# A decoder layer with a mixture of experts: the tail after the last expert put into another order

## The chip, the cores and the metric

The kernel runs on one core of a Trainium2 chip, as one launch. The metric is the device time of the launch in microseconds (us). All times of the trace are us from the start of the profiled execution's span. Engines: PE is TensorE (matmuls; PEld its weight loads), DVE is VectorE, ACT is ScalarE, POOL is GpSimd, SP is SyncE, which here only issues DMAs; SPq is its sequencer.

## The reference, cut to what matters

One layer on 512 tokens of width 2048, all in fp32: a mixer (state-space heads and sparse attention), a LayerNorm, then top-2 routing over 32 experts, a gated per-layer embedding and a second LayerNorm.

```python
h = layer_norm(ALPHA * h + mix, ln1_g[i], ln1_b[i])
ffn = grouped_moe(h, router_w, router_b, w_gate[i], w_up[i], w_down[i])
ple = jax.nn.sigmoid(h @ ple_gate_w[i]) * (p[i] @ ple_w[i])
h = layer_norm(ALPHA * h + ffn + ple, ln2_g[i], ln2_b[i])
```

Only the end of this is touched by the change: summing each token's two expert results, weighted by their gates, into the residual, and the last LayerNorm, `(x - mean) * rsqrt(var + eps) * g + b`, whose result is stored.

## The kernel before, in words

After the mixer the kernel works off the 32 experts in order, each on a block of 64 slots (`CAP`). SP streams each expert's weights into `gu` (gate and up) and `dn` (down); PE computes hidden, gated and down products; ACT evicts the down product into one of two `y_out` buffers; POOL scatters the rows to `scr.yt` in DRAM, one row for each token and choice. If an expert had more tokens than 64, further blocks ("beyond the capacity") are worked off at run time: their number is in `over_info`, each engine loads it into a register (`blocks_beyond`) and skips the code of `If(over > 0)` where it is 0.

Each engine has a program of its own, written out by hand in `expert_programs` (`of_sync`, `of_tensor`, `of_scalar`, `of_vector`, `of_gpsimd`), and the order of the lines is the order of its queue; semaphores tie the queues together. The tail after the last expert works on four tiles of 128 tokens (t = 0 to 3), whose residual lies in `res` (the tile `h`, 128x2048 each):

- SP (L1764 to L1779) loads, once the scatters have landed, the results `y[0][t]` and `y[1][t]` from `scr.yt` into the space of `gu`, 1 MB each, and between tile 1 and tile 2 the two norm rows g and b (`norm_rows` in `keep.gain`, 1 MB each, one row spread over all partitions). Then come SP's `If` and the four stores of the result.
- PE (L1868 to L1876) multiplies for each t a diagonal of gates with `y[1][t]` (L1875) and adds the rows of the last expert, which never go through DRAM, out of `y_out[1]` (`spread_rows`, L1706). The sum stands in one half of PSUM, `t_wide[:, t % 2]`, so tile t waits for the addition (`summed`) of tile t - 2.
- DVE: `add(0, t)` (L2022) adds `y[0][t]`, weighted, to `res`; `add_spread(t)` (L2028) adds PE's half of PSUM, after which `summed` rises. After all four, and DVE's `If`, comes `scale(t)` for each t: L2054 (a 128x1 operation), L2057 (minus mean, times g; in t = 0 behind `norm_here`), L2060 (reciprocal), L2063 (times 1/sigma, plus b), after which `finished` rises and SP stores the tile (L1799).
- ACT (L1964 to L1972) computes for each t the sum (L1965), the mean (L1967) and the squares (L1969), then waits for L2054 of that t and takes the square root (L1972). So it starts on tile t + 1 only after DVE has begun `scale(t)`.

In the kernel before the blocks beyond the capacity come last on every engine, after the four additions, and use `summed`, `spreader` and `y_out[1]`:

Of the kernel before, what the change touches and what calls it, by code (L numbers as in the profile page):

```python
# [1573 lines left out]
def expert_programs(k, w_gate, w_up, w_down, ple_w, ple_gate_w, ln_g, ln_b, scr, keep, out):  # L1574
# [94 lines left out]
    def y_columns(i, b):  # L1669
        return y_out[i][:, b * PW:(b + 1) * PW]  # L1670
# [8 lines left out]

    match, rows_of, spreader, weigh = (keep.hT[:, n, :] for n in range(4))  # L1680
    by_slot = (P, 2 * TT, CAP)
# [19 lines left out]

    def spread_rows(pe, t, first=True):
        for q in range(4):
            half, b = q // 2, q % 2
            own = slice(half * CAP, (half + 1) * CAP)
            last = pe.matmul(t_wide[:, t % 2, q * PW:(q + 1) * PW], spreader[own, t * P:(t + 1) * P], y_out[1][own, b * PW:(b + 1) * PW],  # L1706
                             start=first, stop=True)
        return last

    def match_rows(dve, before, steps):  # L1710

        dve.tensor_scalar(keep.from_block, before, -float(CAP * (N_EXP if before is keep.slots else 1)), None, ALU.add).then_inc(match_step, 1)
        dve.wait_ge(match_step, steps + 1)
        eq = match.rearrange("p (r c) -> p r c", c=CAP)
        dve.tensor_tensor(eq, keep.from_block.unsqueeze(2).broadcast_to(by_slot), keep.places.unsqueeze(1).broadcast_to(by_slot),
                          ALU.is_equal).then_inc(match_step, 1)
        dve.wait_ge(match_step, steps + 2)
        gates = keep.gate[:].rearrange("p n t -> p (n t)")
        dve.tensor_tensor(eq, eq, gates.unsqueeze(2).broadcast_to(by_slot), ALU.mult).then_inc(match_step, 1)
        dve.wait_ge(match_step, steps + 3)  # L1720
        twice = (P, TT, 2, CAP)
        dve.tensor_tensor(rows_of.rearrange("p (t h c) -> p t h c", t=TT, h=2), eq[:, 0:TT].unsqueeze(2).broadcast_to(twice),
                          eq[:, TT:2 * TT].unsqueeze(2).broadcast_to(twice), ALU.add).then_inc(rows_ready, 1)

    def blocks_beyond(eng):
        return eng.value_load(keep.over_info[0:1, 0:1], min_val=0, max_val=MAX_OVER)

    def of_sync(sp):
# [31 lines left out]
        for i in range(1, TT):  # L1760
            gate_and_up(N_EXP - TT + i)
            down_weights(N_EXP - TT + i)

        def results(n, t):  # L1764
            sp.dma_start(y[n][:, t, :], scr.yt[n * SEQ + t * P:n * SEQ + (t + 1) * P, :]).then_inc(y_here[t], 16)
# [7 lines left out]
        for n in range(2):  # L1773
            results(n, 1)
        sp.wait_ge(emb_used, N_EXP)
        for n, v in enumerate((ln_g, ln_b)):
            sp.dma_start(norm_rows[:, n, :], v.broadcast_to((P, D))).then_inc(norm_here, 16)
        for t in range(2, TT):
            for n in range(2):  # L1779
                results(n, t)  # L1780

        over = blocks_beyond(sp)
        with sp.If(over > 0):
            sp.wait_ge(summed, TT)
            with sp.Fori(0, over) as b:

                sp.wait_ge(ov_down, DN_BANKS * b + 1)
                e = sp.value_load(keep.over_info[0:1, bass.ds(b + 1, 1)], min_val=0, max_val=N_EXP - 1)
                for j in range(GU_CHUNKS):
                    for side, v in enumerate((w_gate, w_up)):  # L1790
                        sp.dma_start(gu[j][:, side], v[0, bass.ds(e, 1), j * KG * P:(j + 1) * KG * P, :]
                                     .rearrange("a (p k) n -> p (a k) n", p=P)).then_inc(ov_here, 16)
                for j in range(DN_CHUNKS):
                    sp.dma_start(dn[j][:], w_down[0, bass.ds(e, 1), j * FC * P:(j + 1) * FC * P, :]
                                 .rearrange("a (p f) n -> p (a f) n", p=P)).then_inc(ov_here, 16)

        for t in range(TT):
            sp.wait_ge(finished, t + 1)
            sp.dma_start(out[0, t * P:(t + 1) * P, :], res[:, t, :]).then_inc(out_stored, 16)  # L1799
        sp.wait_ge(out_stored, 16 * TT)  # L1800

    def of_tensor(pe):
# [66 lines left out]
        pe.wait_ge(y_out_ready, DN_BANKS * (N_EXP + 1))  # L1869
        for t in range(TT):  # L1870
            if t >= 2:
                pe.wait_ge(summed, t - 1)
            pe.wait_ge(y_here[t], 32)
            for q in range(4):
                pe.matmul(t_wide[:, t % 2, q * PW:(q + 1) * PW], weigh[:, t * P:(t + 1) * P], y[1][:, t, q * PW:(q + 1) * PW],  # L1875
                          start=True, stop=False)  # L1876
            spread_rows(pe, t, first=False).then_inc(spread, 1)
        with pe.If(over > 0):
            pe.wait_ge(summed, TT)
            pe.sem_inc(ov_down, 1)  # L1880
            with pe.Fori(0, over) as b:
                pe.wait_ge(summed, TT * (b + 1))
                pe.wait_ge(ov_x, 16 * (b + 1))
# [20 lines left out]
                for t in range(TT):  # L1904
                    if t >= 2:
                        pe.wait_ge(summed, TT * (b + 1) + t - 1)
                    spread_rows(pe, t).then_inc(spread, 1)

    def of_scalar(act):
# [37 lines left out]
        turn_of(TURNS - 1)  # L1947
        with act.If(over > 0):
            with act.Fori(0, over) as b:
                act.wait_ge(ov_turned, 2 * b + 2)  # L1950
# [5 lines left out]
                act.wait_ge(rows_turned, b + 2)  # L1956
                act.activation(spreader, gate_bank, ACT.Copy).then_inc(spreader_ready, 1)
                for c in range(DN_BANKS):
                    act.wait_ge(ov_down, 1 + DN_BANKS * b + c + 1)
                    act.activation(y_columns(1, c), down[c][:], ACT.Copy).then_inc(ov_y_out, 1)  # L1960
                act.wait_ge(summed, TT * (b + 2))

# [11 lines left out]
    def of_vector(dve):  # L1974
# [50 lines left out]

        def add_spread(t, before):
            dve.wait_ge(spread, t + 1 if before is None else TT * (before + 1) + t + 1)
            dve.tensor_tensor(res[:, t, :], t_wide[:, t % 2, :], res[:, t, :], ALU.add).then_inc(summed, 1)  # L2028

        add(0, 0, 1)  # L2030
        add(0, 1, 2)
        add_spread(0, None)
        add(0, 2, 3)
        add_spread(1, None)
        add(0, 3, 4)
        add_spread(2, None)
        add_spread(3, None)
        with dve.If(over > 0):
            with dve.Fori(0, over) as b:
                dve.wait_ge(ov_down, DN_BANKS * b + 1)  # L2040
# [8 lines left out]
                for t in range(TT):  # L2049
                    add_spread(t, b)  # L2050
# [180 lines left out]
```

## Time and profile before

| what | value |
|---|---|
| median of 3 runs (lowest, highest) | 2035.91 us (2033.04, 2038.95) |
| the profiled execution: its own time, its span | 2040.69 us, 2038.7 us |
| PE busy | 1922.3 us, 94% |
| DVE busy | 623.8 us, 31% |
| ACT busy | 510.9 us, 25% |
| chain that ended last | DMA 31%, PE 31%, DVE 2%, ACT 1% |

The chain is the work that was followed back from the end of the span: at each step what released it. Up to about 1960 us it goes through the experts' weight loads and matmuls, which the change leaves as they are. What the change moves lies in the last 80 us, so the views to read are those of this stretch: the timeline by engine, the waits, the landing times of the loads, and the granted TensorE clock.

### The profile page before, as it was taken

To read this page: it belongs to the slowest core of one execution; us is meant where nothing else is said; L and a number is where in the kernel's file an instruction comes from. 1 tells how busy PE (TensorE), PEld (TensorE's weight loads), DVE (VectorE), ACT (ScalarE), POOL (GpSimd) and SP (SyncE) were. 2 spreads that over 40 slices of the span, in tenths; PEclk is the share of its full clock that TensorE was granted. 3 is DMA by queue.
4 is the path that set the end of the run, shared out by engine and by line. 5 is a ranking of instruction groups with operands and counts; after the bars stand their busy time and mean duration, and the time that the engine had idled before them with its cause. 6 is when DMAs were issued, how large, how long until landed. Compare 5 with 4: busy or idle time off the path is not lost.

```text
span 2038.7 us, 23716 instructions
## 1 busy us (share of the span) xinstructions
PE 1922.3 (94%) x9147; PEld 1213.6 (60%) x9147; DVE 623.8 (31%) x1141; ACT 510.9 (25%) x961; POOL 118.6 (6%) x146
## 2 busy tenths in 40 slices
PE   7999999999999899997999999989999899998994
PEld 6777777877788777786544535444444445354441
DVE  3223335873655175845101101010110101010116
ACT  3222233132333454234111111111111111011113
POOL 0000000000000000000000000000000000000000
PEclk9999999999999999998999999999999999999997
DMA  6233332423333532527999999999999999999994
GB/s 243 104 114 114 113 113 103 154 83 113 134 113 124 203 139 73 181 95 295 381 415 427 427 417 427 417 427 427 416 428 418 424 427 414 427 424 419 424 417 181
DMA packets 114274, 570.75 MB, mean 280 GB/s; under 512 B 18306, under 2 KB 37422, under 8 KB 86318
## 3 DMA queue, kind: packets, MB, share of 16 engines
q1 hardware_dynamic: 97006, 528.05, 64.2%
q0 software_dynamic: 14400, 34.63, 4.6%
q10 hardware_dynamic: 2816, 7.37, 1.0%
q8 instruction: 33, 0.54, 0.1%
q14 instruction: 19, 0.16, 0.0%
HBM read 547.95 MB, written 38.83 MB: 288 GB/s over the span
## 4 chain that ended last, share of the span: by engine, by line
DMA 31%; PE 31%; DVE 2%; ACT 1%; SPq 1%; issue 1%; POOLq 0%; ACTq 0%
DMA gu<-in_w_up 29%; PE mwide L1621 14%; PE obank L1028 8%; PE mwide L1636 2%; PE mwide L1815 2%; DMA gu<-scratch_yt 1%; DMA xbc<-scratch_xbcT 1%; PE mwide L1875 1%; SPq L1735 0%; DVE h L2063 0%; DVE h L2057 0%; PE mwide L1612 0%; PE obank L1065 0%; PE obank L1082 0%; PE obank L1153 0%
## 5 line engine op out<-in xcount | busy, mean ns | idle before, releaser
L1621 PE MATMUL mwide<-gu,xT 128*64 128x512 f32 x2048 | 464.1, 608 | 47.5 <-DMA gu<-in_w_up 44.3
L1621 PEld LDWEIGHTS mwide<-gu,xT 128*64 128x64 f32 x2048 | 147.3, 140 | 359.6 <-issue 284.4
L319 PE MATMUL bank<-xhi,whi 128*128 128x512 f32 x704 | 283.2, 402 | 6.1 <-issue 5.1
L319 PE MATMUL bank<-xlo,whi 128*128 128x512 f32 x704 | 275.8, 392 | 0.0
L319 PE MATMUL bank<-xhi,wlo 128*128 128x512 f32 x704 | 275.2, 391 | 0.0
L1636 PE MATMUL mwide<-dn,hid_sb 128*64 128x512 f32 x1024 | 226.8, 595 | 1.4 <-DVE hid_sb L2005 1.4
L1815 PE MATMUL mwide<-gain,hT 128*128 128x256 f32 x992 | 219.2, 379 | 0.0
L1815 PEld LDWEIGHTS mwide<-gain,hT 128*128 128x128 f32 x992 | 186.4, 190 | 24.0
L573 DVE TENSOR_TENSOR wlo<-raw,whi 128x2048 fp32r<-128x2048 f32 x53 | 121.5, 2292 | 178.9 <-ACT whi L431 178.7
L1642 DVE COPY token<-slot_token 128x1 int32 (+1 forms) x31 | 4.8, 154 | 539.4 <-PE mwide L1612 539.4
L319 PEld LDWEIGHTS bank<-xhi,whi 128*128 128x128 f32 x704 | 132.9, 189 | 45.7 <-issue 19.5
L1636 PEld LDWEIGHTS mwide<-dn,hid_sb 128*64 128x64 f32 x1024 | 70.7, 137 | 139.8 <-issue 138.2
L319 PEld LDWEIGHTS bank<-xlo,whi 128*128 128x128 f32 x704 | 132.7, 189 | 28.9
L319 PEld LDWEIGHTS bank<-xhi,wlo 128*128 128x128 f32 x704 | 133.0, 189 | 25.6
L431 ACT ACTIVATE whi<-raw 128x2048 fp32r<-128x2048 f32 x53 | 101.5, 1914 | 167.4 <-PE bank L319 113.6
L1921 ACT ACTIVATE both_sb<-mwide 128x512 f32<-128x512 f32 x32 | 19.1, 598 | 486.5 <-PE mwide L1621 486.5
L1941 ACT ACTIVATE y_out<-mwide 128x512 f32<-128x512 f32 x64 | 38.3, 598 | 221.2 <-PE mwide L1636 221.2
L1665 ACT ACTIVATE xT<-mwide,x_gain 128x64 f32<-128x64 f32 x256 | 79.4, 417 | 16.3 <-PE mwide L1612 16.3
L2072 POOL DMA_INDIRECT xg<-scratch_h,token x31 | 42.1, 1357 | 472.0 <-DVE token L1642 472.0
L636 DVE SCALAR_TENSOR_TENSOR score<-relu,iws_pass,score 128x128 f32<-128x128 f32 (+3 forms) x64 | 35.3, 552 | 81.2 <-ACT relu L497 77.8
L2079 POOL DMA_INDIRECT scratch_yt<-y_out,pair x31 | 31.2, 1008 | 457.8 <-ACT y_out L1941 457.8
L1979 DVE TENSOR_TENSOR sig_emb<-mwide,sig_emb 128x256 f32<-128x256 f32 x31 | 13.2, 425 | 144.0 <-PE mwide L1819 144.0
(338 smaller groups left out, 2014.9 us busy)
## 6 DMA issues: line engine op xcount, KB each, us to landing
dn<-in_w_down SPq DMA_DIRECT2D x64, 2048.0 KB, 16.1
gu<-in_w_gate SPq DMA_DIRECT2D x64, 2048.0 KB, 18.0
gu<-in_w_up SPq DMA_DIRECT2D x64, 2048.0 KB, 22.7
raw<-in_w_in SPq DMA_DIRECT2D x52, 1024.0 KB, 4.9
raw<-in_w_out SPq DMA_DIRECT2D x16, 1024.0 KB, 5.2
gain<-in_ple_gate_w SPq DMA_DIRECT2D x8, 2048.0 KB, 17.7
gu<-scratch_yt SPq DMA_DIRECT2D x8, 1024.0 KB, 15.8
scratch_qkT<-stage POOLq DMA_DIRECT2D x16, 256.0 KB, 3.8
```

Source lines behind the costliest of these rows:

```text
L319: last = pe.matmul(acc[t][:], b[:, kk, cut], a[:, kt, :], start=first, stop=final)
L431: act.activation(whi[c % SPLIT_SLOTS][:], raw[:, c], ACT.Copy).then_inc(hi_ready, 1)
L573: dve.tensor_tensor(wlo[s][:], raw[:, c], whi[s][:].bitcast(FP32), ALU.subtract).then_inc(split_ready, 1)
L636: dve.scalar_tensor_tensor(out=score[q][:], in0=relu[:, n % 2, 0:width(q)], scalar=iws_pass[:, q, hh:hh + 1], in1=score[q][:], op0=ALU.mul ...
L1028: last = pe.matmul(acc[t][:], a, b[:, kk, :], start=(not final and kk == 0 and j == 0), stop=(final and kk == KC - 1 and j == 2))
L1621: last = pe.matmul(hid[side * CAP:(side + 1) * CAP, :], xT[:, kt, :], gu[j][:, side, kk, :], start=(kt == 0), stop=(kt == DK - 1))
L1636: last = pe.matmul(down[b][half * CAP:(half + 1) * CAP, :], hid_sb[:, c * FC + f, :], dn[c][:, f, half * HW + b * PW:half * HW + (b + 1) * ...
L1665: last = act.activation(own[:, h, kk], source[:, h, kk], ACT.Identity, bias=gains[1][:, h, kk:kk + 1], scale=gains[0][:, h, kk:kk + 1])
L1815: last = pe.matmul(gate_bank[:, 0:UW], keep.hT[:, kt, t * P:(t + 1) * P], pg[:, kt, :], start=(kt == 0), stop=(kt == DK - 1))
L1941: act.activation(y_columns(i % 2, b), down[b][:], ACT.Copy).then_inc(y_out_ready, 1)
L2072: pool.indirect_dma_start(out=xg[:], out_offset=None, in_=half_rows, in_offset=bass.IndirectOffsetOnAxis(ap=token[:, 0:1], axis=0), bounds ...
L2079: pool.indirect_dma_start(out=half_pairs, out_offset=bass.IndirectOffsetOnAxis(ap=rows, axis=0), in_=y_out[i][:], in_offset=None, bounds_c ...
```

## The change

The blocks beyond the capacity move ahead of the tail on SP, PE and DVE. They get semaphores of their own (`ov_added`, `ov_spread`), a spreader of their own (`ov_spreader`) and the other result buffer (`y_out[0]`), so that the tail's counts no longer depend on them. On SP the norm rows come after all eight results. On DVE `scale` is woven into the additions: `final(2)` is followed by `scale(0)`, `scale(1)`, then `final(3)`, `scale(2)`, `scale(3)`. The last operation of the last tile and its store are done in two halves of 1024 columns (`parts_of`).

```diff
+    def parts_of(t):
+        return [slice(0, D)] if t < TT - 1 else [slice(0, HW), slice(HW, D)]
...
+        over = blocks_beyond(sp)
+        with sp.If(over > 0):
+            with sp.Fori(0, over) as b:
...
+                sp.wait_ge(ov_down, DN_BANKS * (b + 1) + 1)
+                sp.sem_inc(mpassed, 1)
+
         def results(n, t):
...
         for n in range(2):
             results(n, 1)
-        sp.wait_ge(emb_used, N_EXP)
-        for n, v in enumerate((ln_g, ln_b)):
-            sp.dma_start(norm_rows[:, n, :], v.broadcast_to((P, D))).then_inc(norm_here, 16)
         for t in range(2, TT):
             for n in range(2):
                 results(n, t)
-
-        over = blocks_beyond(sp)
-        with sp.If(over > 0):
-            sp.wait_ge(summed, TT)
...
+        sp.wait_ge(emb_used, N_EXP)
+        for n, v in enumerate((ln_g, ln_b)):
+            sp.dma_start(norm_rows[:, n, :], v.broadcast_to((P, D))).then_inc(norm_here, 16)
 
         for t in range(TT):
-            sp.wait_ge(finished, t + 1)
-            sp.dma_start(out[0, t * P:(t + 1) * P, :], res[:, t, :]).then_inc(out_stored, 16)
-        sp.wait_ge(out_stored, 16 * TT)
+            for n, cols in enumerate(parts_of(t)):
+                sp.wait_ge(finished, t + n + 1)
+                sp.dma_start(out[0, t * P:(t + 1) * P, cols], res[:, t, cols]).then_inc(out_stored, 16)
+        sp.wait_ge(out_stored, 16 * (TT + 1))
...
         pe.wait_ge(spreader_ready, 1)
         pe.wait_ge(y_out_ready, DN_BANKS * (N_EXP + 1))
-        for t in range(TT):
...
-            spread_rows(pe, t, first=False).then_inc(spread, 1)
         with pe.If(over > 0):
-            pe.wait_ge(summed, TT)
             pe.sem_inc(ov_down, 1)
...
+        for t in range(TT):
+            if t >= 2:
+                pe.wait_ge(summed, t - 1)
+            pe.wait_ge(y_here[t], 32)
...
+            spread_rows(pe, t, first=False).then_inc(spread, 1)
...
-        add(0, 0, 1)
-        add(0, 1, 2)
-        add_spread(0, None)
-        add(0, 2, 3)
-        add_spread(1, None)
-        add(0, 3, 4)
-        add_spread(2, None)
-        add_spread(3, None)
...
         with dve.If(over > 0):
+            dve.sem_inc(ov_added, 1)
...
-            dve.scalar_tensor_tensor(out=res[:, t, :], in0=res[:, t, :], scalar=rstd[:, t:t + 1], in1=norm_rows[:, 1, :],
-                                     op0=ALU.mult, op1=ALU.add).then_inc(finished, 1)
-
-        for t in range(TT):
-            scale(t)
+            for cols in parts_of(t):
+                dve.scalar_tensor_tensor(out=res[:, t, cols], in0=res[:, t, cols], scalar=rstd[:, t:t + 1], in1=norm_rows[:, 1, cols],
+                                         op0=ALU.mult, op1=ALU.add).then_inc(finished, 1)
+
+        def final(t):
+            dve.wait_ge(spread, t + 1)
+            add_spread(t, summed)
+
+        add(0, 0, 1)
+        add(0, 1, 2)
+        final(0)
+        add(0, 2, 3)
+        final(1)
+        add(0, 3, 4)
+        final(2)
+        scale(0)
+        scale(1)
+        final(3)
+        scale(2)
+        scale(3)
```

Three places in the order of the queues. First DVE, from its last product of expert 31 (L2005) to its branch over the block beyond the capacity; `h` is the residual, `gu` the loaded results, `mwide` PE's sums in PSUM, `dtv` small columns, `gain` the norm rows. Before:

```order
L2005 TENSOR_TENSOR hid_sb<-mwide,act_sig 128x256
L2022 SCALAR_TENSOR_TENSOR h<-gu,gate,h 128x2048 x2
L2028 TENSOR_TENSOR h<-mwide,h 128x2048
L2022 SCALAR_TENSOR_TENSOR h<-gu,gate,h 128x2048
L2028 TENSOR_TENSOR h<-mwide,h 128x2048
L2022 SCALAR_TENSOR_TENSOR h<-gu,gate,h 128x2048
L2028 TENSOR_TENSOR h<-mwide,h 128x2048 x2
L2038 COMPARE_AND_BRANCH
```

Now, from `add(0, 3)` on (the branch stands ahead of all this, behind the product of expert 31):

```order
L2031 SCALAR_TENSOR_TENSOR h<-gu,gate,h 128x2048
L2036 TENSOR_TENSOR h<-mwide,h 128x2048
L2056 TENSOR_SCALAR dtv<-dtv 128x1
L2059 SCALAR_TENSOR_TENSOR h<-h,dtv,gain 128x2048
L2062 RECIPROCAL dtv<-dtv 128x1
L2066 SCALAR_TENSOR_TENSOR h<-h,dtv,gain 128x2048
L2056 TENSOR_SCALAR dtv<-dtv 128x1
L2059 SCALAR_TENSOR_TENSOR h<-h,dtv,gain 128x2048
L2062 RECIPROCAL dtv<-dtv 128x1
L2066 SCALAR_TENSOR_TENSOR h<-h,dtv,gain 128x2048
L2036 TENSOR_TENSOR h<-mwide,h 128x2048
```

The eight rows of `scale(0)` and `scale(1)` moved in between the additions of tile 2 and tile 3, which stood side by side (the row with x2).

Second PE, from the transposes of expert 31's hidden rows (L1629) on. Before:

```order
L1629 MATMUL mwide<-ident,both_sb 128x128 x4
L1636 MATMUL mwide<-dn,hid_sb 64x512 x16
L1875 MATMUL mwide<-gu,hT 128x512 x4
L1706 MATMUL mwide<-y_out,hT 128x512 x4
L1875 MATMUL mwide<-gu,hT 128x512 x4
```

Now:

```order
L1629 MATMUL mwide<-ident,both_sb 128x128 x4
L1636 MATMUL mwide<-dn,hid_sb 64x512 x16
L1876 COMPARE_AND_BRANCH
L1878 UNCONDITIONAL_BRANCH
L1878 ISA
L1880 ISA
L1612 MATMUL mwide<-ident,xg 128x128 x8
```

The branch, and the code that it can skip, moved from behind the four tiles to between the down product and the first tile; the skipped code holds 8 + 4 + 4 transposes (L1612, L1700, L1629) and 32 + 16 + 16 matmuls (L1621, L1636, L1707). The four tiles (L1913 and L1707) follow it.

Third SP, behind the last expert's weights. Before:

```order
L1765 DMA gu<-scratch_yt 128x2048 x4
L1777 DMA gain<-in_ln_g 128x2048
L1777 DMA gain<-in_ln_b 128x2048
L1765 DMA gu<-scratch_yt 128x2048 x4
L1726 TENSOR_LOAD over_info
L1726 ISA x2
L1783 COMPARE_AND_BRANCH
```

Now, from the end of the code that the branch can skip:

```order
L1770 COMPARE_AND_BRANCH
L1769 UNCONDITIONAL_BRANCH
L1785 DMA gu<-scratch_yt 128x2048 x8
L1800 DMA gain<-in_ln_g 128x2048
L1800 DMA gain<-in_ln_b 128x2048
L1805 DMA result<-h 128x2048 x3
L1805 DMA result<-h 128x1024 x2
```

The two loads of the norm rows (L1777) moved behind the loads of tiles 2 and 3, the load of the number of blocks and its branch ahead of all ten, and the last store became two.

## Rows read from the trace of the kernel before

**Rows 1.** The page: engines (share, instructions), and the hidden product's matmuls of all experts.
```profile
PE 1922.3 (94%) x9147; PEld 1213.6 (60%) x9147; DVE 623.8 (31%) x1141; ACT 510.9 (25%) x961; POOL 118.6 (6%) x146
L1621 PE MATMUL mwide<-gu,xT 128*64 128x512 f32 x2048 | 464.1, 608 | 47.5 <-DMA gu<-in_w_up 44.3
```
**Rows 2.** Chain that ended last, 1900 to 2039 us (start, duration, what).
```profile
2013.05 2.13 issue
```
**Rows 3.** Timeline, DVE: start, duration, line, operation, count, [idle before <-releaser].
```profile
1998.61 2.35 DVE L2022 SCALAR_TENSOR_TENSOR h<-gu,gate,h 128x2048 f32<-128x2048 f32 x1 [5.22 <-DMA gu<-scratch_yt]
...
2003.59 2.35 DVE L2022 SCALAR_TENSOR_TENSOR h<-gu,gate,h 128x2048 f32<-128x2048 f32 x1 [0.30 <-DMA gu<-scratch_yt]
...
2007.49 2.29 DVE L2028 TENSOR_TENSOR h<-mwide,h 128x2048 f32<-128x2048 f32 x1 [1.55 <-PE mwide L1706]
...
2012.97 2.29 DVE L2028 TENSOR_TENSOR h<-mwide,h 128x2048 f32<-128x2048 f32 x1 [3.19 <-PE mwide L1706]
...
2017.69 2.35 DVE L2063 SCALAR_TENSOR_TENSOR h<-h,dtv,gain 128x2048 f32<-128x2048 f32 x1
...
2022.47 2.35 DVE L2063 SCALAR_TENSOR_TENSOR h<-h,dtv,gain 128x2048 f32<-128x2048 f32 x1
...
2032.04 2.35 DVE L2063 SCALAR_TENSOR_TENSOR h<-h,dtv,gain 128x2048 f32<-128x2048 f32 x1
```
**Rows 4.** Timeline, PE, the tiles' sums.
```profile
1984.67 3.67 PE L1875 MATMUL mwide<-gu,hT 128*128 128x512 f32 x8 [0.74 <-ACT y_out L1941]
...
1990.19 3.70 PE L1875 MATMUL mwide<-gu,hT 128*128 128x512 f32 x8
...
1993.82 1.99 PE L1706 MATMUL mwide<-y_out,hT 64*128 64x512 f32 x8
...
1998.72 6.72 PE L1875 MATMUL mwide<-gu,hT 128*128 128x512 f32 x8 [2.90 <-DMA gu<-scratch_yt]
...
2010.92 1.99 PE L1706 MATMUL mwide<-y_out,hT 64*128 64x512 f32 x8
```
**Rows 5.** Busy times by stretch: PE, PEld, DVE, ACT, POOL, granted clock, DMA share, GB/s.
```profile
2002.00:2003.00 1.00, 1.00 (x2) 0.34 (x1) 1.00 (x1) 0.00 (x0) 0.00 (x0) 0.50 0.06 25
...
2036.00:2037.00 1.00, 0.00 (x0) 0.00 (x0) 0.00 (x0) 0.00 (x0) 0.00 (x0) 0.50 0.98 401
```
**Rows 6.** DMA issues of the norm rows: count, KB, us to landing.
```profile
gain<-in_ln_g SPq DMA_DIRECT2D x1, 1024.0 KB, 13.9
gain<-in_ln_b SPq DMA_DIRECT2D x1, 1024.0 KB, 17.8
```
**Rows 7.** Timeline, ACT, tile 0's first pass and its square root.
```profile
1993.42 1.91 ACT L1965 ACTIVATE gu<-h 128x2048 f32<-128x2048 f32 x1 [8.86 <-DVE h L2028]
...
2015.36 0.20 ACT L1972 ACTIVATE dtv<-dtv 128x1 f32<-128x1 f32 x1 [16.27 <-DVE dtv L2054]
```
**Rows 8.** Timeline, PE: down to hidden product, within a turn and at its end.
```profile
1048.09 7.09 PE L1636 MATMUL mwide<-dn,hid_sb 128*64 128x512 f32 x32
1055.01 13.90 PE L1621 MATMUL mwide<-gu,xT 128*64 128x512 f32 x64
...
1078.18 7.09 PE L1636 MATMUL mwide<-dn,hid_sb 128*64 128x512 f32 x32
1085.34 7.09 PE L1621 MATMUL mwide<-gu,xT 128*64 128x512 f32 x32
```
**Rows 9.** SP's waits, 1900 to 2039 us: total, times, longest; then its timeline from 1955.
```profile
SPq L1765 <- DMA scratch_yt<-y_out,pair: 4.7, 1, 4.7
...
1971.92 3.40 SPq L1765 DMA_DIRECT2D gu<-scratch_yt  x4
...
1975.84 0.45 SPq L1777 DMA_DIRECT2D gain<-in_ln_b  x1
```
**Rows 10.** DMA queues, 1980 to 1990 us: packets, MB, share of 16 engines.
```profile
q8 instruction: 1, 0.02, 0.7%
```
**Rows 11.** Groups on DVE by shape: busy, mean ns of one.
```profile
L636 DVE SCALAR_TENSOR_TENSOR score<-relu,iws_pass,score 128x512 f32<-128x512 f32 x16 | 12.0, 752 | 21.4 <-ACT relu L497 20.6
```

More of the change, by code:

```diff
@@ L1678, in expert_programs @@
     ov_down, ov_y_out, cleared, emptied = (sem(n) for n in ("ov_down", "ov_y_out", "mcleared", "emptied"))
-    match, rows_of, spreader, weigh = (keep.hT[:, n, :] for n in range(4))
+    match, rows_of, spreader, weigh, ov_spreader = (keep.hT[:, n, :] for n in range(5))
+    ov_added, ov_spread = sem("ov_added"), sem("ov_spread")
     by_slot = (P, 2 * TT, CAP)
@@ L1700, in turn_rows, with spread_rows @@
         return last
-    def spread_rows(pe, t, first=True):
+    def spread_rows(pe, t, first=True, of_block=spreader, rows=y_out[1]):
         for q in range(4):
@@ L1705, in spread_rows @@
             own = slice(half * CAP, (half + 1) * CAP)
-            last = pe.matmul(t_wide[:, t % 2, q * PW:(q + 1) * PW], spreader[own, t * P:(t + 1) * P], y_out[1][own, b * PW:(b + 1) * PW],
+            last = pe.matmul(t_wide[:, t % 2, q * PW:(q + 1) * PW], of_block[own, t * P:(t + 1) * P], rows[own, b * PW:(b + 1) * PW],
                              start=first, stop=True)
@@ L1762, in of_sync @@
             down_weights(N_EXP - TT + i)
+        over = blocks_beyond(sp)
+        with sp.If(over > 0):
+            with sp.Fori(0, over) as b:
+                sp.wait_ge(ov_down, DN_BANKS * b + 1)
+                e = sp.value_load(keep.over_info[0:1, bass.ds(b + 1, 1)], min_val=0, max_val=N_EXP - 1)
+                for j in range(GU_CHUNKS):
+                    for side, v in enumerate((w_gate, w_up)):
+                        sp.dma_start(gu[j][:, side], v[0, bass.ds(e, 1), j * KG * P:(j + 1) * KG * P, :]
+                                     .rearrange("a (p k) n -> p (a k) n", p=P)).then_inc(ov_here, 16)
+                for j in range(DN_CHUNKS):
+                    sp.dma_start(dn[j][:], w_down[0, bass.ds(e, 1), j * FC * P:(j + 1) * FC * P, :]
+                                 .rearrange("a (p f) n -> p (a f) n", p=P)).then_inc(ov_here, 16)
+                sp.wait_ge(ov_down, DN_BANKS * (b + 1) + 1)
+                sp.sem_inc(mpassed, 1)
         def results(n, t):
@@ L1774, in of_sync @@
             results(n, 1)
+        for t in range(2, TT):
+            for n in range(2):
+                results(n, t)
         sp.wait_ge(emb_used, N_EXP)
@@ L1869, in of_tensor @@
         pe.wait_ge(y_out_ready, DN_BANKS * (N_EXP + 1))
-        for t in range(TT):
[L1871 to L1876, printed above, removed]
-            spread_rows(pe, t, first=False).then_inc(spread, 1)
         with pe.If(over > 0):
-            pe.wait_ge(summed, TT)
             pe.sem_inc(ov_down, 1)
             with pe.Fori(0, over) as b:
-                pe.wait_ge(summed, TT * (b + 1))
+                pe.wait_ge(ov_added, TT * b + 1)
                 pe.wait_ge(ov_x, 16 * (b + 1))
@@ L1905, in of_tensor @@
                     if t >= 2:
-                        pe.wait_ge(summed, TT * (b + 1) + t - 1)
-                    spread_rows(pe, t).then_inc(spread, 1)
+                        pe.wait_ge(ov_added, TT * b + t)
+                    spread_rows(pe, t, of_block=ov_spreader, rows=y_out[0]).then_inc(ov_spread, 1)
+                pe.wait_ge(ov_added, TT * (b + 1) + 1)
+                pe.sem_inc(mpassed, 1)
+        for t in range(TT):
+            if t >= 2:
+                pe.wait_ge(summed, t - 1)
+            pe.wait_ge(y_here[t], 32)
+            for q in range(4):
+                pe.matmul(t_wide[:, t % 2, q * PW:(q + 1) * PW], weigh[:, t * P:(t + 1) * P], y[1][:, t, q * PW:(q + 1) * PW],
+                          start=True, stop=False)
+            spread_rows(pe, t, first=False).then_inc(spread, 1)
     def of_scalar(act):
@@ L1948, in of_scalar @@
         with act.If(over > 0):
+            act.wait_ge(y_stored[0], STORED * (N_EXP // 2))
             with act.Fori(0, over) as b:
@@ L1956, in of_scalar @@
                 act.wait_ge(rows_turned, b + 2)
-                act.activation(spreader, gate_bank, ACT.Copy).then_inc(spreader_ready, 1)
+                act.activation(ov_spreader, gate_bank, ACT.Copy).then_inc(spreader_ready, 1)
                 for c in range(DN_BANKS):
                     act.wait_ge(ov_down, 1 + DN_BANKS * b + c + 1)
-                    act.activation(y_columns(1, c), down[c][:], ACT.Copy).then_inc(ov_y_out, 1)
-                act.wait_ge(summed, TT * (b + 2))
+                    act.activation(y_columns(0, c), down[c][:], ACT.Copy).then_inc(ov_y_out, 1)
+                act.wait_ge(ov_added, TT * (b + 1) + 1)
         for t in range(TT):
@@ L2024, in add, with add_spread @@
             dve.wait_ge(first_added, count)
-        def add_spread(t, before):
-            dve.wait_ge(spread, t + 1 if before is None else TT * (before + 1) + t + 1)
-            dve.tensor_tensor(res[:, t, :], t_wide[:, t % 2, :], res[:, t, :], ALU.add).then_inc(summed, 1)
-        add(0, 0, 1)
-        add(0, 1, 2)
-        add_spread(0, None)
-        add(0, 2, 3)
-        add_spread(1, None)
-        add(0, 3, 4)
-        add_spread(2, None)
-        add_spread(3, None)
+        def add_spread(t, done):
+            dve.tensor_tensor(res[:, t, :], t_wide[:, t % 2, :], res[:, t, :], ALU.add).then_inc(done, 1)
         with dve.If(over > 0):
+            dve.sem_inc(ov_added, 1)
             with dve.Fori(0, over) as b:
@@ L2049, in of_vector @@
                 for t in range(TT):
-                    add_spread(t, b)
+                    dve.wait_ge(ov_spread, TT * b + t + 1)
+                    add_spread(t, ov_added)
         def scale(t):
```

13 lines of the change are left out of this document (removed).

## Prediction

> **What bounds the kernel now.** I read the page first: 2048 matmuls of the hidden product are 32 experts with 64 each [rows 1], so no block beyond the capacity is worked off with these inputs. All code of those blocks, wherever it stands, is a branch that is taken past it, and the first part of the change can give or cost only branches. Up to about 1960 us the chain is the experts' weights and matmuls, which stay as they are. I therefore read the tail alone, engine by engine.
>
> DVE's timeline [rows 3] shows three stretches. Up to 2003.59 it waits for loads: the addition of tile 2 starts at 1998.61 after 5.22 us of idling for a load. Then it waits for PE: the additions L2028 of tiles 2 and 3 start at 2007.49 and 2012.97, after 1.55 and 3.19 us of idling. From 2012.97 on it has no gap: the first L2063 ends at 2017.69 + 2.35 = 2020.04, the next starts 4.78 us after the first one did, and the last ends at 2034.39. So DVE's queue sets the end, and it was let go late, because PE's third tile was late. PE's timeline [rows 4] shows why: tiles 0 and 1 run without a gap from 1984.67 to 1993.82 + 1.99 = 1995.81, then PE idles 2.90 us for the load of tile 2 and comes back with half the granted clock (0.50, so 1.2 GHz) [rows 5]: the first half of tile 2 takes 6.72 us where it took 3.67 and 3.70 at 2.4 GHz. That load came late because the norm rows went ahead of it: b was issued at 1975.84 [rows 9] and landed 17.8 us later [rows 6], at 1993.6; nothing needs it before L2057 of tile 0. The loads land in the order of their issue, two of them each 5.0 us: 1993.6, 1998.6, 2003.6.
>
> **The change part by part.**
>
> *Norm rows last.* The sixth landing, 1993.6, becomes tile 2's last result, the eighth (1998.6) tile 3's, and the tenth (2003.6) the norm row b. PE's tile 2 then follows tile 1 without waiting. Two tiles took 1995.81 - 1984.67 = 11.14 us, one 5.57, so tile 2 ends at 2001.38. DVE is ready a little earlier: it adds tile 3's result from 1998.6 and is done at 1998.6 + 2.35 = 2001.0. DVE starts an addition 0.06 us after PE's end (2012.91 to 2012.97). The addition of tile 2 would start at 2001.44 in place of 2007.49.
>
> *The branch on PE.* It now stands between the wait for the last `y_out` and the first matmul, so what it costs moves all four tiles. The nearest row is the branch at the end of a turn: the hidden product starts 1085.34 - 1078.18 = 7.16 us after the down product there, and 1055.01 - 1048.09 = 6.92 us within a turn [rows 8], a difference of 0.24 us. The other end is DVE's branch, which stands in the 2.13 us of "issue" in the chain [rows 2], though most of that is the running addition. A gain is excluded, since nothing is taken out ahead of it. I take 0.24 us, as it is the same engine's, and keep 0 to 2.1 us. The addition starts at 2001.7: **-5.8 us**.
>
> A DMA for instructions took 0.7% of 16 engines in 10 us, 1.1 us, in the saturated stretch, and PE lost nothing by it [rows 10]. The Trainium skill, Runtime: NRT & Kernel Launch, Instruction fetch mechanics, says that a taken branch whose target is not in the window already fetched stops the engine until that page of 256 instructions has come. The skipped code here has 64 matmuls of two passes and 16 transposes, each pass with its weight load (as many loads as matmuls in [rows 1]), 288 instructions, so the target lies at least one page on; by that rule the time could be 1.1 us above my sum, and in my sum the next page is there already.
>
> *Scaling woven in.* Before, 26.90 us lay between the start of tile 2's addition and the end of the last L2063: 5.48 to the next addition, 2020.04 - 2012.97 = 7.07 for that addition and a whole `scale`, and three more of 4.78. Now it is an addition with `scale(0)` 7.07, `scale(1)` 4.78, then 0.04 and again 7.07 for tile 3's addition with `scale(2)`, and 4.78: 23.74 us, **-3.2 us**. PE's tile 3 is done by 2007.2 and is wanted at 2013.5, so DVE's old idle time of 3.19 us for it is what goes. ACT allows it: it starts tile 1's sums when `scale(0)` has begun, as before, and the rhythm of 4.78 us that it kept up with before is not shortened anywhere; tile 0's first pass starts at 1993.42 as now, long ahead, and its root waited 16.27 us for DVE [rows 7]. What is late next is the norm rows: they land at 2003.6 and L2057 of tile 0 wants them at 2001.7 + 2.3 = 2004.0. A cover of 0.4 us is thin; each us by which they land later costs one. Their loads took 13.9 and 17.8 us among neighbours of the same pace, so I take nothing, and keep 0 to 2 us.
>
> *Last store in halves.* A quarter-size operation of this kind (512 columns) takes 0.752 us [rows 11], the whole one 2.35 [rows 3]: 1.04 ns a column, 1.28 us for 1024. Two halves cost 2.56, 0.2 more. The store moves 1.05 MB at 401 GB/s [rows 5], 2.6 us; the first half now goes while DVE does the second, so that 1.3 us are left behind the last operation: **-1.1 us** with the 0.2. Bounds: +0.2, if a half store takes as long as a whole one, to -1.3.
>
> *SP's branch ahead of the loads, DVE's ahead of the additions.* SP waits 4.7 us for a scatter before the first load at 1971.92 [rows 9]; DVE waits for loads there, too. ACT's stays where it was. I cost these at nothing; without that cover each is the 0.24 us of PE.
>
> **Sum:** -5.8 - 3.2 - 1.1 = -10.1 us on an execution of 2040.69 us (span 2038.7). That execution is 4.8 us above the median of the runs shown, 2035.91; nothing in the tail says that the difference lies there, so the saving comes off the median: 2025.8 us.
>
> **The rivals.**
>
> *The loads land no earlier.* If 16 engines take the ten loads mixed and not in order, tile 2 comes at 1998.6 and tile 3 at 2003.6 as now. Then only weaving and halves count: 2007.49 + 23.74 + 0.2 ends at 2031.4, -3.0, and the store -1.3: 2031.6 us, within 0.3%. Against it: the neighbours' landings follow the order of issue.
>
> *A thin cover breaks.* The norm rows land up to 2 us later than needed, or PE stands still long enough at its branch to come back at 1.2 GHz and loses the 6.72 - 3.67 = 3.1 us once: 2028 to 2029 us, or with both 2031. For it: DMA was still busy with a remainder of 0.06 at 2002 [rows 5], and PE idled only 2.90 us before it was found at half clock. Against: PE now has no idle time between tiles.
>
> *The branch must fetch code.* PE stands for one code transfer, 1.1 us: 2026.9 us. For it: it jumps over some 290 instructions. Against: the turns' ends cost 0.24.
>
> *Slower: the code fetch queues behind the loads.* PE's branch at 1984.6 stands just when ten loads of 1 MB fill the DMA engines up to 2003.6. If its code came only behind them, PE would begin at 2003.6, three tiles at 5.57 and 3.1 for the half clock would put tile 2's addition at 2023.4 in place of 2001.7: 2047.5 us. It decides for slower from a stand of 10 us, or 7 with the clock. Against it: the code transfer during the same saturation took 1.1 us without a wait on PE.
>
> **How the numbers follow.** Forecast as summed 0.66; code fetch of 1.1 us 0.13; a thin cover 0.10; loads no earlier 0.08; slower 0.03. A measurement tells 0.3%, 6.1 us, from no change. The first three cases clear this, save half of the thin covers and the part of them that three scattered runs blur (they spread over 5.9 us): faster 0.83, same 0.14, slower 0.03. The range begins at no branch cost and -1.3 for the store, 2025.3, less some 2 us for the median of three runs, 2023.0; it ends at 2031.0, with the thin covers inside and the unmoved loads and the slower case outside.
>
> **What would show it.** In the changed trace: PE's four tiles in one piece at granted clock 1.00, from about 1984.9 to 2007.2; no idle time of DVE between the addition of tile 2 (2001.7) and the end but some tenths; the first L2059 not waiting for a load by more than 0.5 us; the last operation's halves of 1.2 to 1.3 us, ending at about 2025.6; the span 10 us shorter and the same up to 1960. It is wrong if PE has a gap before its first tile of over 1 us, if tile 2's first half again takes over 4 us, or if DVE idles for `gain`.

## The result, and the profile after

The changed kernel takes 2031.12 us (median of 20 runs, 2028.97 to 2033.64), the kernel before 2036.7 us in the same set (20 runs, 2033.04 to 2039.77): 5.6 us less, a ratio of 0.9973 with a 95% interval of 0.9967 to 0.9979, so 4.3 to 6.7 us. I had forecast 10.1 us and 2025.8 us; 2031.12 lies just above the range's end of 2031.0. The sign was right, the size was not.

The odd thing is that the two profiles differ by more: the spans are 2038.7 and 2030.4 us, 8.3 less. Where these 8.3 come from can be read in the timelines. PE of the changed kernel (start, duration, line, operation, count, idle time before it):

```profile
1959.87 13.90 PE L1621 MATMUL mwide<-gu,xT 128*64 128x512 f32 x64
...
1976.61 8.78 PE L1636 MATMUL mwide<-dn,hid_sb 128*64 128x512 f32 x32 [1.39 <-DVE hid_sb L2014]
1986.70 3.70 PE L1913 MATMUL mwide<-gu,hT 128*128 128x512 f32 x8 [1.31 <-ACT y_out L1949]
...
1997.81 3.70 PE L1913 MATMUL mwide<-gu,hT 128*128 128x512 f32 x8
...
2007.00 1.99 PE L1707 MATMUL mwide<-y_out,hT 64*128 64x512 f32 x8
```

The four tiles run in one piece at full clock, as forecast, where the kernel before had a gap and a slow half tile [rows 4]. But they begin at 1986.70 and not at 1984.9. The last expert's down product (L1636) took 8.78 us in place of the usual 7.09, and the idle time behind ACT's last eviction is 1.31 us in place of 0.74. The windows of this kernel show the first of these as a stretch at half the granted clock, 0.50, 1.2 GHz (columns as in [rows 5]):

```profile
1978.00:1979.00 1.00, 1.00 (x4) 0.24 (x2) 0.00 (x0) 0.00 (x0) 0.00 (x0) 0.50 0.95 385
...
1998.00:1999.00 1.00, 1.00 (x3) 0.49 (x3) 0.63 (x1) 1.00 (x2) 0.00 (x0) 1.00 0.91 377
```

Ahead of it PE had been idle for 1.39 us, waiting for DVE's `hid_sb`, as it is in the kernel before. DVE of the changed kernel:

```profile
2000.58 2.34 DVE L2031 SCALAR_TENSOR_TENSOR h<-gu,gate,h 128x2048 f32<-128x2048 f32 x1
2003.56 2.29 DVE L2036 TENSOR_TENSOR h<-mwide,h 128x2048 f32<-128x2048 f32 x1 [0.64 <-PE mwide L1707]
...
2005.83 2.34 DVE L2059 SCALAR_TENSOR_TENSOR h<-h,dtv,gain 128x2048 f32<-128x2048 f32 x1
...
2015.34 2.28 DVE L2036 TENSOR_TENSOR h<-mwide,h 128x2048 f32<-128x2048 f32 x1
...
2024.83 2.48 DVE L2066 SCALAR_TENSOR_TENSOR h<-h,dtv,gain 128x1024 f32<-128x1024 f32 x2
```

From the addition of tile 2 at 2003.56 there is no idle time to the end, and L2059 waits for no load. That stretch is 2027.31 - 2003.56 = 23.75 us; the forecast had 23.74 and 0.2 for the halves. The end follows 3.1 us behind it (2030.4 - 2027.31), where 4.3 us lay before (2038.7 - 2034.39).

### The profile page after: what moved, and what is told of

Same layout as the page of the kernel before. It is cut to its first block, busy times and chain, and to the rows that moved or that the text cites. A ratio compares the mean times of both kernels' runs of the same rounds, so it can differ in the third digit from the quotient of the medians.

```text
span 2030.4 us, 23718 instructions
## 1 busy us (share of the span) xinstructions
PE 1927.5 (95%) x9147; PEld 1218.0 (60%) x9147; DVE 623.6 (31%) x1142; ACT 510.9 (25%) x961; POOL 118.3 (6%) x146
## 4 chain that ended last, share of the span: by engine, by line
PE 33%; DMA 28%; DVE 2%; ACT 1%; SPq 0%; issue 0%; DVEq 0%; POOLq 0%; ACTq 0%
DMA gu<-in_w_up 27%; PE mwide L1621 15%; PE obank L1028 8%; PE mwide L1636 4%; PE mwide L1821 3%; DMA xbc<-scratch_xbcT 1%; PE mwide L1612 1%; PE mwide L1913 1%; SPq L1739 0%; DVE h L2059 0%; ACT hT L1271 0%; DVE h L2066 0%; PE obank L1065 0%; PE mwide L1825 0%; PE obank L1082 0%
## 5 line engine op out<-in xcount | busy, mean ns | idle before, releaser
L1621 PE MATMUL mwide<-gu,xT 128*64 128x512 f32 x2048 | 469.8, 614 | 41.2 <-DMA gu<-in_w_up 38.0
L1621 PEld LDWEIGHTS mwide<-gu,xT 128*64 128x64 f32 x2048 | 149.4, 141 | 356.8 <-issue 289.7
L1636 PE MATMUL mwide<-dn,hid_sb 128*64 128x512 f32 x1024 | 228.5, 599 | 1.4 <-DVE hid_sb L2014 1.4
L1636 PEld LDWEIGHTS mwide<-dn,hid_sb 128*64 128x64 f32 x1024 | 71.1, 137 | 141.1 <-issue 139.5
```

Source lines behind the costliest of these rows:

```text
L1621: last = pe.matmul(hid[side * CAP:(side + 1) * CAP, :], xT[:, kt, :], gu[j][:, side, kk, :], start=(kt == 0), stop=(kt == DK - 1))
L1636: last = pe.matmul(down[b][half * CAP:(half + 1) * CAP, :], hid_sb[:, c * FC + f, :], dn[c][:, f, half * HW + b * PW:half * HW + (b + 1) * ...
```

## The experiments

Theories. A: the half-clock stretches of PE come and go between executions of one program. B: they belong to the program. C, which grew out of A: the timed runs of the kernel before mostly lack the half clock that both of its first profiles have in tile 2. To compare traces whose experts' part ends a little earlier or later, I measure the tail: from the start of expert 31's hidden product (the last L1621 with x64) to the end of the span; 2038.7 - 1960.10 = 78.6 us before, 2030.4 - 1959.87 = 70.5 after.

### Both kernels again

No edit.

> The kernel before once more, for a second profile. Theory A (half-clock stretches of PE in the tail come and go between executions of the same program): the down product L1636 of expert 31 takes 7.1 or 8.8 us and the first half of tile 2 (L1875) 3.7 or 6.7 us, not both as in the first profile; with tile 2 at full clock its addition starts near 2004.4 in place of 2007.49 and the span is some 3 us shorter, about 2035.6. Theory B (they belong to the program): the same rows as in the first profile, 7.1 and 6.7 us, addition at 2007.5, span 2038 to 2039.

> The changed kernel once more. Theory A: the down product L1636 of expert 31 takes 7.1 or 8.8 us, by chance; where it takes 7.1, PE's first tile starts near 1985.0 and the addition of tile 2 near 2001.9. Theory B: 8.8 us again, first tile at 1986.7, addition at 2003.6. In both the wait from the end of the last y_out to the first tile is 0.66 us, as the branch stands there.

Both came out as theory B has it: tails of 78.6 and 70.5 us, the same slow half tile in the one, the same 8.78 us in the other. Theory A seemed to fall, with two profiles of each kernel; more profiles turned this round.

> The changed kernel again, unchanged, for a third profile and a ratio beside the others of this set. Theory C: ratio 0.9973 as before; the down product of expert 31 takes 7.1 or 8.8 us by chance of the execution. Theory B: 8.8 us.

This one had 7.09 us for the down product; ratio 0.9972 (0.9962 to 0.9982):

```profile
1961.30 13.90 PE L1621 MATMUL mwide<-gu,xT 128*64 128x512 f32 x64
...
1978.03 7.09 PE L1636 MATMUL mwide<-dn,hid_sb 128*64 128x512 f32 x32 [1.39 <-DVE hid_sb L2014]
1986.43 3.70 PE L1913 MATMUL mwide<-gu,hT 128*128 128x512 f32 x8 [1.31 <-ACT y_out L1949]
```

Its tail is 2030.2 - 1961.30 = 68.9 us: the same program, 1.6 us shorter.

### One part undone at a time

Norm rows between tile 1 and tile 2 again:

```diff
+        sp.wait_ge(emb_used, N_EXP)
+        for n, v in enumerate((ln_g, ln_b)):
+            sp.dma_start(norm_rows[:, n, :], v.broadcast_to((P, D))).then_inc(norm_here, 16)
         for t in range(2, TT):
             for n in range(2):
                 results(n, t)
-        sp.wait_ge(emb_used, N_EXP)
...
```

> The changed kernel with the norm rows loaded between tile 1 and tile 2, as before. Theory A: tile 2's results land at 1998.6, tile 3's at 2003.6, DVE adds tile 3's until 2006.0, so tile 2's addition starts at 2006.0 with PE at full clock, at 2007.4 with half: 2.4 to 3.9 us later than in the changed kernel, and as much longer; ratio to the kernel before about 0.9988. My sum in the prediction said 5.8 us for this part. Rival (the loads' order is worth nothing): same time as the changed kernel.

Ratio 0.9990 (0.9981 to 0.9999), tail 72.7 us, so 2.2 us in the trace for this part, not 5.8 and a little less than the 2.4 to 3.9 expected. Timed, 0.9990 against the changed kernel's 0.9973 is 3.5 us, give or take some 2. DVE's rows show what bounds it: it waits 3.62 us for tile 2's result, and its own addition of tile 3's result, not PE, comes last ahead of tile 2's addition.

```profile
1999.17 2.35 DVE L2031 SCALAR_TENSOR_TENSOR h<-gu,gate,h 128x2048 f32<-128x2048 f32 x1 [3.62 <-DMA gu<-scratch_yt]
...
2004.13 2.35 DVE L2031 SCALAR_TENSOR_TENSOR h<-gu,gate,h 128x2048 f32<-128x2048 f32 x1 [0.29 <-DMA gu<-scratch_yt]
2006.52 2.29 DVE L2036 TENSOR_TENSOR h<-mwide,h 128x2048 f32<-128x2048 f32 x1
```

The scaling behind all four additions again:

```diff
         final(2)
-        scale(0)
-        scale(1)
         final(3)
+        scale(0)
+        scale(1)
         scale(2)
```

> The changed kernel with all four additions ahead of the first scaling. Theory A, as in the prediction: DVE idles about 3.2 us for PE's tile 3 (between 2005.9 and 2009.1), and everything behind is 3.2 us later; ratio to the kernel before about 0.9989. Rival (weaving only moves the idle time into ACT's chain): no difference to the changed kernel.

Ratio 0.9995 (0.9986 to 1.0004), tail 73.9 us: 3.3 us longer than 70.5, as forecast (timed, against 0.9973, 4.5 us, give or take some 2), and the idle time of 3.19 us is back:

```profile
2001.92 2.29 DVE L2036 TENSOR_TENSOR h<-mwide,h 128x2048 f32<-128x2048 f32 x1 [0.64 <-PE mwide L1707]
2007.40 2.29 DVE L2036 TENSOR_TENSOR h<-mwide,h 128x2048 f32<-128x2048 f32 x1 [3.19 <-PE mwide L1707]
```

The last store whole:

```diff
-        return [slice(0, D)] if t < TT - 1 else [slice(0, HW), slice(HW, D)]
+        return [slice(0, D)]
```

> The changed kernel with the last tile's operation and store in one piece. As predicted for the halves: last operation 2.35 us in place of 2.48, and from its end to the end of the span 4.3 us in place of 3.1: 1.1 us longer. Rival (a half store takes as long as a whole one): 0.1 us shorter.

Its down product took 7.09 us, so it stands beside after_timed: tail 2028.1 - 1958.20 = 69.9 us, 1.0 longer. The halves are worth what was forecast, in the trace; a single profile does not time it.

PE's branch ahead of the two waits, which then stand behind it (and inside it, for blocks that there may be):

```diff
-        pe.wait_ge(spreader_ready, 1)
-        pe.wait_ge(y_out_ready, DN_BANKS * (N_EXP + 1))
         with pe.If(over > 0):
+            pe.wait_ge(spreader_ready, 1)
+            pe.wait_ge(y_out_ready, DN_BANKS * (N_EXP + 1))
...
+        pe.wait_ge(spreader_ready, 1)
+        pe.wait_ge(y_out_ready, DN_BANKS * (N_EXP + 1))
         for t in range(TT):
```

> The changed kernel with PE's branch ahead of the two waits (spreader and last y_out) in place of behind them. Theory: the branch costs its time only because it stands behind the wait; here it passes while ACT evicts, so that the first tile starts 0.10 us after the end of the last y_out, as in the kernel before, in place of 0.66, and all behind it 0.56 us earlier. Rival (the branch itself costs 0.6 us wherever it stands, or code must be fetched): 0.6 us or more remain.

The idle time ahead of tile 0 is 0.74 us, as in the kernel before, in place of 1.31, and the tail 70.0 us at the same slow down product:

```profile
1975.36 8.78 PE L1636 MATMUL mwide<-dn,hid_sb 128*64 128x512 f32 x32 [1.39 <-DVE hid_sb L2016]
1984.89 3.67 PE L1915 MATMUL mwide<-gu,hT 128*128 128x512 f32 x8 [0.74 <-issue]
```

So the branch costs 0.57 us here where it stands behind the wait, and nothing that shows where it passes during it. Whether the 0.57 us are the branch itself or a short fetch of code, this run does not separate, as either would pass during the wait.

### Norm rows last, alone

The same move of lines in the kernel before.

> The kernel before with the norm rows loaded last, nothing else changed. In the trace the addition of tile 2 starts at 2001.4 in place of 2007.49 and the end is 6.0 us earlier, as the prediction's term says without the branch. Theory C: timed it gains only the 3.0 us that are not the half clock, ratio 0.9985. Theory A: 6.0 us, ratio 0.997.

Ratio 0.9992 (0.9984 to 1.0001): 1.6 us (-0.2 to 3.3). That excludes the 6.0; the 3.0 stand at the interval's end. In its trace the down product took 8.78 us and all four tiles came that much later; the tail is 74.3 us. PE's tile 2 follows without idle time, and DVE waits 3.19 us for tile 3:

```profile
1995.38 3.70 PE L1875 MATMUL mwide<-gu,hT 128*128 128x512 f32 x8
```

```profile
2006.62 2.29 DVE L2028 TENSOR_TENSOR h<-mwide,h 128x2048 f32<-128x2048 f32 x1 [3.19 <-PE mwide L1706]
```

What it has to be held against came last, below.

### Is PE's idle time the cause of the half clock?

Spare matmuls, whose results are not used, in PE's idle time ahead of tile 2 of the kernel before (six, then three), or ahead of the down product of the changed one (three):

```diff
+            if t == 2:
+                for _ in range(6):
+                    pe.matmul(t_wide[:, 0, 0:PW], k.ident[:], match, start=True, stop=True)
             pe.wait_ge(y_here[t], 32)
```

```diff
                 turn_hidden(pe).then_inc(hid_turned, 1)
+                if final:
+                    for _ in range(3):
+                        pe.matmul(emb_bank, k.ident[:], match, start=True, stop=True)
```

> The kernel before with six spare matmuls on PE in the 2.9 us in which it idles for the load of tile 2. Theory A: tile 2's first half takes 3.7 in place of 6.7 us, the addition of tile 2 starts at 2004.4 in place of 2007.5, and the profiled span is 3.0 us shorter. If the timed runs of the kernel before have the half clock in nearly all cases, they gain 3.0 us (ratio 0.9985), and the prediction's term of 5.8 us had this part right; if they mostly lack it, the ratio is 1.000 within 0.0005, and 3 us of the predicted gain was never there outside the profile. Rival: half clock in spite of the matmuls, 6.7 us.

> The kernel before with three spare matmuls in PE's idle time ahead of tile 2 (6 passes of 0.45 us are 2.7 us and fit into the 2.9; the six of before_busy took 5.3 and ran over by 2.3). Theory C (the profiled executions of the kernel before have the half clock in tile 2, the timed ones mostly do not): the trace shows 3.7 us for tile 2's first half and an end 3.0 us earlier than in the first profile, but the timed ratio to the kernel before is 1.000, within 0.0010. Theory A (timed runs have it, too): ratio 0.9985.

> The changed kernel with three spare matmuls on PE (into a bank that is free, results not used) in the 1.39 us in which it idles ahead of expert 31's down product. Theory A: the idle time is what lets the clock fall there; the down product takes 7.1 in place of 8.8 us, the first tile starts at 1985.0, and the trace is 1.7 us shorter until DVE, ready 0.64 us before PE, sets the start of the last stretch: 0.6 to 1.7 us. If the timed runs gain as much, they had the half clock, too. Rival (the clock falls whatever PE does there): 8.8 us again.

I had missed in the first of these that a matmul in fp32 is two passes of 0.45 us: six are 12 passes and 5.4 us, longer than the idle time of 2.9. The rows of before_busy:

```profile
1994.51 5.42 PE L1875 MATMUL mwide<-hT,ident 128*128 128x512 f32 x12
1999.77 3.60 PE L1878 MATMUL mwide<-gu,hT 128*128 128x512 f32 x8
```

Tile 2's half took 3.60 us, and the tail is 77.7 us, 0.9 shorter; but timed it was slower, 1.0020 (1.0011 to 1.0029), 4.1 us (2.2 to 5.9). That cannot be, if the timed runs had the 3.1 us of half clock which these matmuls take away. before_fit, with three, had ratio 1.0004 (0.9995 to 1.0013): the 3.0 us that a first half tile of 3.60 us should give back were not there in the timed runs. Its profile fell on 8.78 us for the down product, so that tile 2 started at 2000.05, 1.4 us after its load, and the tail of 76.9 us is not the one that was expected. after_busy had 7.09 us for the down product, but its spare matmuls, 2.74 us, ran 1.1 us past the idle time there (same mistake), tail 69.95; ratio 0.9981 (0.9972 to 0.9990). As 7.09 us come without them too, it shows nothing of the cause. That idle time lets the clock fall was not shown by these three.

### More executions of the kernel before

> The kernel before, unchanged, for a third profile. Theory C: an execution in which tile 2's first half runs at full clock (3.7 us) takes about 2037 us, one with 6.7 us about 2040; where the down product takes 8.8 us, PE idles only 1.2 us ahead of tile 2, tile 2 starts no later than else and has full clock. Theory B: 6.7 us and 2040 us again.

> The kernel before, unchanged, for a fourth profile. Theory C: 3.7 us for tile 2's first half and about 2037 us, or 6.7 us and about 2040. Theory B: 6.7 us and 2040 us.

> The kernel before, unchanged, for a fifth profile. Theory C: 3.7 us for tile 2's first half and about 2037 us, or 6.7 us and about 2040. Theory B: 6.7 us and 2040 us.

Two of the three were of the kind that theory C asked for. Timeline of before_p3, PE and then DVE:

```profile
1960.05 13.90 PE L1621 MATMUL mwide<-gu,xT 128*64 128x512 f32 x64
...
1976.79 8.78 PE L1636 MATMUL mwide<-dn,hid_sb 128*64 128x512 f32 x32 [1.39 <-DVE hid_sb L2005]
...
1998.58 3.67 PE L1875 MATMUL mwide<-gu,hT 128*128 128x512 f32 x8 [1.12 <-DMA gu<-scratch_yt]
```

```profile
2005.83 2.29 DVE L2028 TENSOR_TENSOR h<-mwide,h 128x2048 f32<-128x2048 f32 x1
...
2009.79 2.29 DVE L2028 TENSOR_TENSOR h<-mwide,h 128x2048 f32<-128x2048 f32 x1 [1.67 <-PE mwide L1706]
...
2028.86 2.35 DVE L2063 SCALAR_TENSOR_TENSOR h<-h,dtv,gain 128x2048 f32<-128x2048 f32 x1
```

The slow down product delays tiles 0 and 1 by 1.7 us, which costs nothing, as PE waits for the load of tile 2 anyhow; it waits 1.12 us in place of 2.90, and tile 2 then runs at full clock. The tail is 2035.5 - 1960.05 = 75.5 us. before_p5 is the same (8.78 us, then 1.50 us of idling and 3.67 us; tail 75.8). before_p4 is the other kind, as in the first two profiles:

```profile
1974.38 7.09 PE L1636 MATMUL mwide<-dn,hid_sb 128*64 128x512 f32 x32 [1.39 <-DVE hid_sb L2005]
...
1996.27 6.64 PE L1875 MATMUL mwide<-gu,hT 128*128 128x512 f32 x8 [2.91 <-DMA gu<-scratch_yt]
```

Its tail is 78.6 us. The times of these executions were 2037.52 (p3), 2038.18 (p4, whose experts were done 2.4 us earlier) and 2037.22 us (p5), the first two profiles' 2040.69 and 2040.38.

| down product of expert 31 | tail before | tail after | difference |
|---|---|---|---|
| 7.09 us, full clock | 78.6 (three profiles) | 68.9 (after_timed) | -9.7 us |
| 8.78 us, half clock | 75.5, 75.8 (p3, p5) | 70.5, 70.5 (first two) | -4.9 to -5.3 us |

only_norm_last, whose 74.3 us have the 8.78 us as well, stands 1.2 to 1.5 us below the kernel before of its own kind, near the 1.6 us that it gained in the timed runs. In this kind that is all that the order of the loads can give PE: the 1.12 to 1.50 us for which it idles ahead of tile 2.

The timed runs of before_busy and before_fit fit this kind, too. Spare matmuls of 5.42 us in an idle time of 1.12 to 1.50 us put tile 2 off by 3.7 to 4.1 us (an estimate from these rows: 5.26 us from the first spare matmul to tile 2, set behind tile 1 of p3 and p5); 4.1 us were measured. before_fit's own trace, 76.9 us, is 1.1 to 1.4 us longer than p3 and p5; 0.8 us were measured (-1.0 to 2.6). In the other kind the two would have been 0.9 and some 3 us shorter. So most of the timed runs of the kernel before were not of the kind that I had read. A third kind, with neither half-clock stretch, was in none of its five profiles, but the times do not exclude it: with tile 2's first half at 3.67 us in place of 6.72 in the rows that I had read, before_busy would lose some 2.3 us and the change gain some 6.6 (estimates), both at the ends of their intervals.

### A version without PE's idle time ahead of tile 0

As branch_first, and the weighted matmuls of tile 0, which need nothing of the last expert, ahead of the waits:

```diff
                           start=True, stop=False)
+            if t == 0:
+                pe.wait_ge(spreader_ready, 1)
+                pe.wait_ge(y_out_ready, DN_BANKS * (N_EXP + 1))
             spread_rows(pe, t, first=False).then_inc(spread, 1)
```

> As branch_first, and tile 0's weighted matmuls (L1913) ahead of the wait for the last y_out, which only spread_rows needs. Theory: PE goes from the down product into tile 0 with no idle time; compared with the changed kernel the four tiles start 1.3 us earlier, and as PE's tile 2 sets the start of DVE's last stretch, the end is 1.3 us earlier, at most until DVE's addition of tile 3's results (ready 0.64 us before PE in the changed kernel) sets it: then 0.6 to 0.7 us. Ratio to the kernel before 0.9966 to 0.997. Rival (the norm rows' landing sets it next): L2059 waits for a load and nothing is gained.

> The version with tile 0's weighted matmuls ahead of the wait for y_out once more, for more timed runs. In its trace the last stretch of DVE starts 2.6 us earlier than in the changed kernel's first trace, and the norm rows set it; as timed runs of the changed kernel have the 8.8 us of the down product only in part, I expect 0.5 to 2 us: ratio 0.9963 to 0.9972.

PE goes on without a gap, and the tails are 68.3 us (full clock) and 69.2 us (half clock), 0.6 and 1.3 shorter than the changed kernel's of the same kind. In the first of them the norm rows have become what L2062 waits for, the rival of that expectation:

```profile
2001.52 2.35 DVE L2062 SCALAR_TENSOR_TENSOR h<-h,dtv,gain 128x2048 f32<-128x2048 f32 x1 [0.24 <-DMA gain<-in_ln_b]
```

The branch stands here between the down product and tile 0 with no wait ahead of it, and tile 0 begins 1981.60 - 1974.57 = 7.03 us after the down product, against 6.92 us from a down product to the next hidden product within a turn [rows 8]:

```profile
1974.57 7.09 PE L1636 MATMUL mwide<-dn,hid_sb 128*64 128x512 f32 x32 [1.39 <-DVE hid_sb L2017]
1981.60 3.70 PE L1913 MATMUL mwide<-gu,hT 128*128 128x512 f32 x8
```

By that comparison the branch cost some 0.1 us there.

Timed, the ratios are 0.9972 (0.9962 to 0.9983) and 0.9975 (0.9966 to 0.9984): no different from the changed kernel's 0.9973. It beats the kernel before; that it beats the changed one is not shown.

## Why the prediction was wrong

*What bounds the tail, and the order of the loads*: right. The tiles run in one piece, the loads land in order of issue, and branches on SP and DVE cost nothing that shows: SP's first load goes out 11.65 us after expert 31's hidden product begins (1971.52 - 1959.87), before it was 11.82 [rows 9].

*Norm rows last, -5.8 us*: this step failed, by its size. I priced it as 2007.49 in place of 2001.7, and 3.05 us of that were the half clock in tile 2 [rows 4]. In executions of that kind the addition of tile 2 did move from 47.4 to 42.0 us into the tail, -5.4, and the whole tail by 9.7 of the 10.1 us forecast. But there is another kind, in which the half clock falls into the down product, some 20 us earlier. The kernel before does not feel it there: the 1.7 us go into PE's wait for the load, and tile 2 keeps full clock; its addition is at 45.8 to 46.2 us. In the changed kernel PE no longer waits for that load, so the same 1.7 us are on the path, and the addition is at 43.7: -2.1 to -2.5 us. Alone, the order of the loads took 1.2 to 1.5 us off the tail of this kind and 1.6 us (-0.2 to 3.3) off the timed runs. The change made PE's tail the bound and with it every delay ahead of it.

I had both signs of this before me. The profiled execution stood 4.8 us above the median, and I wrote that nothing in the tail says that the difference lies there; 3.05 us of it very likely did, since executions of the other kind took 2037.2 and 2037.5. And "thin cover" asked only whether PE would fall to half clock behind its branch, not ahead of it, in the down product.

*The branch on PE, +0.24 us*: measured 0.57. The row I took was a branch that no wait stands ahead of. The bounds of 0 to 2.1 held. The sign that I had set, a gap of over 1 us ahead of the first tile, came true with 1.31 us, but 0.74 of these stood there before. The Trainium skill, Runtime: NRT & Kernel Launch, Instruction fetch mechanics, has a taken branch stop its engine for a fetch where the target is not in the pages already fetched. No stop of 1.1 us, what a code transfer took [rows 10], shows at that branch: it cost 0.57 us behind the wait and some 0.1 us in weigh_first.

*Weaving, -3.2 us*: right in the kind that I had read, 26.90 to 23.75; in the other the stretch was 25.4 us before (2028.86 + 2.35 - 2005.83), so -1.6. It was shorter there because DVE waited only 1.67 us for tile 3. With the norm rows last that wait is 3.19 us again (only_norm_last), and no_weave, of the second kind as well, gives 3.3 us for the weaving: what it is worth depends on which part is counted first. *Halves, -1.1*: right; 1.0 in whole_store.

Summed for the second kind: -2.1 to -2.5, -1.6, and -1.2 behind DVE's last operation (3.1 us in place of 4.3), so -4.9 to -5.3. With each part as it was measured singly the sum is the same: -1.2 to -1.5 for the loads, +0.57 for the branch, -3.3 for the weaving and -1.0 for the halves (whole_store, of the first kind), -4.9 to -5.2. The tails give -4.9 to -5.3 and the timed runs -5.6 (4.3 to 6.7). If all timed runs are of one of the two kinds, and in the same shares for both kernels, about nine in ten are of the second: (9.7 - 5.6) / (9.7 - 5.1), an estimate that the interval stretches from two thirds to all. Of the 17 profiles without spare matmuls at that place, ten were of the second kind. What decides the kind of an execution stays open, and so does whether the share differs between profiled and timed runs: of a timed run only the mean granted clock of the whole run is on record (0.977 to 0.985 for the changed kernel), and the 1.7 us that its half-clock stretch costs move that by less than 0.001.

Of the rivals, "a thin cover breaks" named the right resource at the wrong place. The slower case, code behind the loads, did not occur.

## What to carry to other kernels

Compare the profiled execution's own time with the spread of the timed ones before pricing a wait by it: if it lies at the top, look for the stretch that only some executions have, and take several profiles of the same program. Taking away a wait exposes everything that it hid, delays of the same engine from well ahead of it too; price a change for each kind of execution. The branch that is always skipped cost 0.57 us behind a wait here and some 0.1 us or nothing that shows ahead of one, so it belongs ahead.

## What I had not expected of the hardware

With the same 1.39 us of idling ahead of the same down product, PE got half clock (8.78 us) in ten profiles of these kernels and full clock (7.09 us) in seven, and both the kernel before and the changed one have profiles of either kind. The Trainium skill, TensorE: Matmul & The Clock Gate, Part 1, says that the gate's changes are not tied to the kernel's start, so that the same kernel shows slow stretches of different length from run to run; these profiles agree that it differs from run to run, though here the place of the slow stretch changes and its cost at one place hardly does (8.78 us in all ten). And in the kernel before a half clock at one place made the execution shorter, 75.5 against 78.6 us, as it fell into a wait and the later one at tile 2 then did not come.
